# Running a block's output stages beside the next block's mixing stages in a hybrid decoder layer, with the setup's loads reordered

## The chip, the cores and the metric

The kernel runs on the 8 cores of one Trainium2 chip. Each core takes one of 8 prompts (2048 tokens) and 16 of 128 sample sequences (8 tokens each); there is no exchange between cores. The metric is the device time of one execution in microseconds, that of the slowest core.

## What is computed

One decoder layer. A projection of the normalised input feeds two groups: gated linear attention (GLA, 4 heads, chunks of 64 tokens with a state carried from chunk to chunk) and S5 (32 groups, each a diagonal complex state of 64, a linear recurrence over time). Both are normalised, joined, projected and added to the input; then a SwiGLU feed-forward part. Cut to what matters:

```python
h = rms_norm(x, g_pre_mix)
q, k, v, g, gk_lr, u = split(h @ w_in)
lg = log_sigmoid(gk_lr @ w_gk2 + b_gk) / 16
o_gla, S = gla_chunked(q / 8, k, v, lg, S, 64)
o_gla = rms_norm(o_gla, gla_norm) * silu(g)
y5 = gelu(s5_scan(u, ...) + d_skip * u)
y5 = rms_norm(y5 * sigmoid(y5 @ w_s5_glu), s5_norm)
x = x + rms_norm(concat([o_gla, y5]) @ w_o, g_post_mix)
f = (silu(h2 @ w_gate) * (h2 @ w_up)) @ w_down      # h2 = rms_norm(x, g_pre_ffn)
x = x + rms_norm(f, g_post_ffn)
```

The outputs are x for prompt and sample tokens and the final states.

## The kernel before, in words

The program records instructions for five engines in the order in which the Python code calls them (`Sched`, L37). Each engine runs its list in that order; a wait is put in where a buffer (`Buf`) was last written or is still read by another engine. So the order of the calls is the order on each engine, and nothing is rearranged later. PSUM has 8 banks: seven are handed out in turn (`pbank`, L222), the eighth holds GLA's output.

**Setup** (L272 to L565). Vectors are loaded by SP. Then come 35 small loads for the S5 tables (`log_dt`, `b_re`, `b_im` and 32 pieces of `c_re` and `c_im`), all with the buffer `b_tb` as their target, so that each waits for the one before; they stand alternately on SP's and ACT's queue (L401 to L411). Next are 20 weight loads with a cast (`load_cast`, L368) through three staging buffers on SP's queue, cast by ACT and DVE. GpSimd then builds row masks into `b_tb` (`range_col`, L419), and DVE computes the tables.

**Mixing** (L566 to L1008). The tokens are cut into blocks: 16 meta tokens, 128 sample tokens, then 8 prompt blocks of 256 tokens (two tiles of 128). A block passes six stages.

- A (L667): load, normalise and transpose each tile, then the projections (gate, `uT`, q, k, silu gate). 15 steps.
- B (L701): GLA for each tile in turn: k and v for the tile, the decay factors by exp and log, the attention product, two chunks with an update of the state `Sg` after each, the head norm, and the result into the lower half of `mixT`. For the sample block there are 16 short chunks, each with a state loaded and stored by SP.
- C (L815): S5's input products, evacuated by DVE and ACT in turn into `HL`.
- D (L853): the recurrence, on DVE: 8 x 5 steps inside the groups, then 8 groups of 5 steps that depend on each other, with a small copy on ACT after each group. At the end the carry states are cast into `Hpb`.
- E (L894): S5's output as a convolution from `uT` and `Hpb`, gelu, the gated product (GLU), the norm, and the result into the upper half of `mixT`.
- F (L936): for each tile the output projection `mixT @ w_o`, the norm, the residual, and the store to `x1_scratch`.

Stages A, B and D are generators. Every `yield` ends a step, and `merge` (L977) takes in each round a number of steps from each generator that is still alive: one of B, three of D, one of A of the next block. The loop over the blocks:

```python
for i, b in enumerate(blocks):
    stageC(b)
    gl = [(stageB(b), 1), (stageD(b), 3)]
    if i + 1 < nb:
        gl.append((stageA(blocks[i + 1]), 1))
    merge(gl)
    if b.need_out:
        stageE(b)
        stageF(b)
```

A prompt block's B has 30 steps: per tile three up to the attention product and one with it, four after each of two sets of state updates (one per head), and three for the norm and the result.

**Feed-forward** (L1008 to L1121) follows behind a barrier and is not touched.

The functions that the change touches:

Of the kernel before, what the change touches and what calls it, by code (L numbers as in the profile page):

```python
# [182 lines left out]
def build_nc():  # L183
# [196 lines left out]

    b_tb = Buf("tb")
# [200 lines left out]
    Hpb = AR.alloc([NCH, 16, 2], BF16); b_Hpb = Buf("Hpb")  # L582
# [33 lines left out]
    scP = AR.alloc([16, 16, 2], F32); scQ = AR.alloc([16, 16, 2], F32); b_sc = Buf("sc")  # L616
    h0in = yy.rearrange("p a b c -> p (a b c)")[0:16, :]; b_h0in = Buf("h0in")
# [27 lines left out]
    def mk_block(idx, kind, tiles, x1row0):  # L645
# [6 lines left out]
        b.uT = uTs[idx % 2]; b.b_uT = b_uTs[idx % 2]  # L652
# [48 lines left out]
    def stageB(b):  # L701
        kind, need_out, mty = b.kind, b.need_out, b.mty
        hT, b_hT, qT, b_qT, kT, b_kT = b.hT, b.b_hT, b.qT, b.b_qT, b.kT, b.b_kT
        sg, b_sg, gkT, b_gkT = b.sg, b.b_sg, b.gkT, b.b_gkT
        mb = mty["buf"]
        col = 0
        for ti, (src, ntok) in enumerate(b.tiles):
# [53 lines left out]
            if kind != "sample":  # L761
                for ci, (a, b_) in enumerate(chunks):
# [131 lines left out]
    def stageE(b):  # L894
        ntb, nch = b.ntb, b.nch
        uT, b_uT = b.uT, b.b_uT
        for ft in range(4):
            bk, bb_ = pbank()
            mms = []
            for s_ in range(T5):  # L900
# [12 lines left out]
                [b_uT, b_vec, bb_], [b_y5])  # L913
        yv = y5[:, :, 0:ntb]; gv = y5g[:, :, 0:ntb]; av = tA[:, :, 0:ntb]
        act(av, yv, AF.Square, [b_y5], [b_tA])
        ts("dve", av, av, 0.044715, 1.0, ALU.mult, ALU.add, [b_tA], [b_tA])
        tt("dve", av, av, yv, ALU.mult, [b_tA, b_y5], [b_tA])
        act(av, av, AF.Sigmoid, [b_tA], [b_tA], scale=2.0 * math.sqrt(2.0 / math.pi))
        tt("dve", gv, yv, av, ALU.mult, [b_tA, b_y5], [b_y5g])
        cp("act", y5gb[:, :, 0:ntb], gv, [b_y5g], [b_y5gb])  # L920
        for fo in range(4):
# [3 lines left out]
            act(tA[:, fo, 0:ntb], bk[:, 0:ntb], AF.Sigmoid, [bb_], [b_tA])  # L925
        tt("dve", gv, gv, av, ALU.mult, [b_tA, b_y5g], [b_y5g])
# [4 lines left out]
        S.op("dve", lambda e, o=tB[:, 0:ntb]: e.reciprocal(o, o), [b_tB], [b_tB])  # L931
        for fi in range(4):
            stt("dve", mixT[:, 4 + fi, 0:ntb], gv[:, fi, :], s5n[:, fi:fi + 1], tB[:, 0:ntb],
                ALU.mult, ALU.mult, [b_y5g, b_vec, b_tB], [b_mixT])

    def stageF(b):  # L936
        col = 0
        tAf = tA.rearrange("p a b -> p (a b)")
        junk = y5gb.rearrange("p a b -> p (a b)")
        for ti, (src, ntok) in enumerate(b.tiles):  # L940
# [24 lines left out]
            dma("sp", x1d[b.x1row0 + c0:b.x1row0 + c0 + ntok, :], X[0:ntok, :], [bX], [], bX)  # L965

# [202 lines left out]
```

How the kernel before makes its waits and increments, by code:

```python
                def body(eng):  # L132
                    for (waits, fn, inc) in self.ops[ename]:
                        for (k, v) in waits:
                            eng.wait_ge(sems[k], v)
                        if fn is not None:
                            ins = fn(eng)
                            ins.then_inc(sems[inc[0]], inc[1])
```

## Time and profile before

| | us |
|---|---|
| time, median of 2 runs | 2290.24 (2288.27 to 2292.22) |
| time of the profiled execution | 2291.68 |
| its span, slowest core (core 1) | 2290.1 |
| spans of the 8 cores | 2276.4 to 2290.1 |
| setup, up to the first block's load | 239.1 |
| mixing, up to the feed-forward part's first load | about 1414 |
| busy in the span: PE, DVE, ACT, GpSimd | 1282.6, 781.9, 675.9, 52.9 |

Times in the trace count from the span's start. PE is TensorE, PEld its weight loads, DVE the vector engine, ACT the scalar engine, POOL GpSimd, SPq and ACTq the queues that issue loads and stores. A line number is that of the instruction's call; where a helper records an operation (L241 and L239 for products, L253 for activations, L256, L260, L264 for DVE operations, L268 and L269 for copies, L278 for loads and stores) many places share one line, so shapes and the order of time tell them apart.

### The profile page before, as it was taken

How to read it: one execution, taken by the hardware profiler on the slowest of the kernel's cores; microseconds unless marked ns; L12 is line 12 of the kernel's file. 1: busy time of each engine (PE TensorE's matmuls, PEld its weight loads, DVE VectorE, ACT ScalarE, POOL GpSimd, SP SyncE). 2: the span in 40 equal slices, each digit the busy share in tenths (PEclk: the TensorE clock that was granted, in tenths of full speed). 3: DMA queues.
4: the chain of work that ended last, by engine and by line, in shares of the span. 5: the costliest groups of instructions: out<-in, count | busy, mean ns of one | idle time of the engine just before them, and what ended most of it. 6: DMA issues, size and time to landing. Idle time of an engine off the chain costs nothing.

```text
span 2290.1 us, 26084 instructions; the slowest of 8 cores (2276.4 to 2290.1 us)
## 1 busy us (share of the span) xinstructions
PE 1282.6 (56%) x8808; PEld 780.2 (34%) x8808; DVE 781.9 (34%) x1669; ACT 675.9 (30%) x1296; POOL 52.9 (2%) x146
## 2 busy tenths in 40 slices
PE   0004545025566465663655546453349779797996
PEld 0003444013434243442433425332114334343444
DVE  0064201122634435444463534536212222223122
ACT  0210213113335234252333424322231323224122
POOL 0320000000000000000000000000000000000000
PEclk9999857555677666776667767666669989898998
DMA  0520794411001010100101001010163301103011
GB/s 17 173 69 0 96 127 82 77 44 37 1 19 37 1 56 1 43 14 0 56 1 48 9 1 56 1 37 1 58 185 119 127 21 44 68 1 111 1 41 44
DMA packets 42533, 110.03 MB, mean 48 GB/s; under 512 B 10121, under 2 KB 18674, under 8 KB 40450
## 3 DMA queue, kind: packets, MB, share of 16 engines
q1 hardware_dynamic: 38098, 90.80, 12.5%
q0 software_dynamic: 1472, 17.30, 6.0%
q8 instruction: 72, 1.18, 0.2%
q10 hardware_dynamic: 2832, 0.26, 0.1%
q14 instruction: 59, 0.48, 0.1%
HBM read 105.31 MB, written 37.63 MB: 62 GB/s over the span
## 4 chain that ended last, share of the span: by engine, by line
PE 45%; DMA 15%; DVE 14%; ACT 14%; issue 9%; DVEq 1%; SPq 1%; ACTq 0%; POOL 0%; POOLq 0%
PE bank L241 39%; DVE arena L256 8%; PE bank L239 5%; ACT arena L253 5%; ACT arena L268 4%; DVE arena L264 3%; DMA arena<-xp 3%; DMA arena<-sgla 3%; DMA arena<-wd_bf 3%; DMA arena<-wu_bf 2%; ACT L253 2%; DVE arena L260 2%; DMA arena<-s_c_im 1%; DMA arena<-s_c_re 1%; DVE arena L269 1%
## 5 line engine op out<-in xcount | busy, mean ns | idle before, releaser
L241 PE MATMUL bank<-arena 128*128 128x512 bf16 (+13 forms) x7036 | 1140.4, 329 | 811.7 <-ACT arena L253 181.6
L241 PEld LDWEIGHTS bank<-arena 128*128 128x128 bf16 (+7 forms) x7036 | 685.8, 124 | 1257.9 <-issue 950.0
L256 DVE TENSOR_TENSOR arena<-arena 128x256 f32<-128x256 f32 (+7 forms) x824 | 355.8, 436 | 357.4 <-ACT arena L253 256.3
L253 ACT ACTIVATE arena<-bank 128x512 f32<-128x512 f32 (+7 forms) x355 | 171.0, 487 | 520.5 <-PE bank L241 504.7
L239 PE MATMUL bank<-arena 128*64 128x64 bf16 (+6 forms) x1772 | 145.8, 275 | 182.6 <-ACT arena L268 172.3
L239 PEld LDWEIGHTS bank<-arena 128*64 128x64 bf16 (+2 forms) x1772 | 94.8, 125 | 238.3 <-issue 225.8
L253 ACT ACTIVATE arena<-arena 128x1 f32<-128x1 f32 (+7 forms) x188 | 100.2, 533 | 250.6 <-DVE arena L264 108.0
L256 DVE TENSOR_TENSOR arena<-arena,bank 128x512 bf16<-128x512 f32 (+1 forms) x110 | 66.8, 607 | 284.1 <-PE bank L241 264.2
L264 DVE SCALAR_TENSOR_TENSOR arena<-arena,bank 64x128 f32<-64x128 f32 (+2 forms) x232 | 82.5, 355 | 211.2 <-PE bank L241 161.0
L253 ACT ACT_TABLE_LOAD x85 | 109.1, 1283 | 88.4 <-PE bank L241 58.7
L268 ACT CAST arena<-bank 64x256 bf16<-64x256 f32 (+7 forms) x166 | 70.1, 422 | 141.1 <-PE bank L241 139.2
L268 ACT CAST arena<-arena 64x512 bf16<-64x512 f32 (+3 forms) x75 | 61.6, 832 | 152.7 <-DMA arena<-sgla 98.0
L807 DVE RECIPROCAL arena<-arena 128x512 f32<-128x512 f32 x17 | 57.0, 3353 | 92.8 <-ACT arena L253 92.8
L260 DVE TENSOR_SCALAR arena<-bank,arena 128x128 bf16<-128x128 f32 (+2 forms) x108 | 38.9, 360 | 94.3 <-ACT arena L1068 60.2
L256 DVE TENSOR_TENSOR arena<-bank,arena 128x256 bf16<-128x256 f32 (+3 forms) x52 | 31.0, 596 | 112.2 <-ACT arena L253 68.7
L264 DVE SCALAR_TENSOR_TENSOR arena<-arena 64x512 bf16<-64x512 bf16 (+3 forms) x74 | 42.6, 576 | 70.1 <-ACT arena L253 64.9
L268 ACT COPY arena<-bank 128x256 f32<-128x256 f32 (+6 forms) x58 | 29.2, 504 | 104.7 <-DVE arena L269 79.0
L268 ACT COPY arena<-arena 128x32 f32<-128x32 f32 x74 | 16.1, 217 | 139.0 <-DVE arena L256 138.2
L269 DVE COPY arena<-bank 128x256 f32<-128x256 f32 (+5 forms) x51 | 24.3, 480 | 89.0 <-PE bank L241 69.8
L264 DVE SCALAR_TENSOR_TENSOR arena<-bank,arena 128x512 f32<-128x512 f32 x68 | 51.0, 750 | 7.7 <-DVE arena L1102 0.5
L260 DVE TENSOR_SCALAR arena<-arena 128x256 f32<-128x256 f32 (+6 forms) x35 | 15.9, 454 | 90.0 <-ACT arena L377 70.7
L1068 ACT ACTIVATE arena<-bank,arena 128x128 bf16<-128x128 f32 x68 | 24.9, 366 | 47.0 <-DVE arena L260 47.0
(29 smaller groups left out, 213.5 us busy)
## 6 DMA issues: line engine op xcount, KB each, us to landing
arena<-x_scratch SPq DMA_DIRECT2D x34, 512.0 KB, 3.9
arena<-xp SPq DMA_DIRECT2D x32, 512.0 KB, 4.2
x_scratch<-arena SPq DMA_DIRECT2D x17, 512.0 KB, 2.9
arena<-w_in SPq DMA_DIRECT2D x8, 1032.0 KB, 8.3
yp<-arena SPq DMA_DIRECT2D x16, 512.0 KB, 2.9
wg_bf<-w_gate POOLq DMA_DIRECT2D x8, 704.0 KB, 13.0
wu_bf<-w_up POOLq DMA_DIRECT2D x8, 704.0 KB, 12.8
wd_bf<-w_down POOLq DMA_DIRECT2D x22, 256.0 KB, 4.1
```

The lines of the kernel that those rows point to most:

```text
L239: ins = e.matmul(o, lhsT=l, rhs=r, start=st, stop=sp_, skip_group_check=True)
L241: ins = e.matmul(o, lhsT=l, rhs=r, start=st, stop=sp_)
L253: return S.op("act", lambda e: e.activation(out, in_, func, **kw), reads, writes)
L256: return S.op(eng, lambda e: e.tensor_tensor(out, a, b, op), reads, writes)
L260: return S.op(eng, lambda e: e.tensor_scalar(out, a, s1, None, op0), reads, writes)
L264: return S.op(eng, lambda e: e.scalar_tensor_tensor(out, in0, sc, in1, op0, op1), reads, writes)
L268: return S.op("act", lambda e: e.copy(out, in_), reads, writes)
L269: return S.op(eng, lambda e: e.tensor_copy(out, in_), reads, writes)
L807: S.op("dve", lambda e, o=rst[:, :, 0:ntok]: e.reciprocal(o, o), [b_rst], [b_rst])
L1068: m_=gpf_col[:, kt_:kt_ + 1]: e.mul(o, i_, m_), [bb_, b_gcol], [b_h2T])
```

## The change

Stages E and F become generators too (14 steps for a prompt block: four of the convolution, two of gelu, four of GLU, the norm, the last pass, and one per tile of F). They are chained into `stageEF`, and the previous block's `stageEF` is added, with weight 1, to the merge of the current block. Only the last block's E and F stand alone. B gives one `yield` after a set of state updates where it gave four, so a prompt block's B has 18 steps. `uT` has three copies, `mixT` and `Hpb` two. To make room, the sample block's state buffers `S0`, `S1` and `S0b` lie on `tA`, `y5gb` and `tB`, with one copy of `S1` and `S0b`. In the setup the weight loads are called ahead of the small loads, and all small loads are issued by ACT.

```diff
+    for kt in range(8):
+        load_cast(win[:, kt, :], b_win, w_in[kt * 128:(kt + 1) * 128, :], DIN, gpm_col[:, kt:kt + 1])
...
-    dma("sp", ldt_all, log_dt.partition_broadcast(128), [], [b_tb], b_tb)
-    dma("sp", Bre, b_re.rearrange("(r p) j -> p r j", p=128), [], [b_tb], b_tb)
+    dma("act", ldt_all, log_dt.partition_broadcast(128), [], [b_tb], b_tb)
+    dma("act", Bre, b_re.rearrange("(r p) j -> p r j", p=128), [], [b_tb], b_tb)
...
-                dma("sp" if blk == 0 else "act", cin[prl * 16:(prl + 1) * 16, blk, :].rearrange("p (g n) -> p g n", g=2),
+                dma("act", cin[prl * 16:(prl + 1) * 16, blk, :].rearrange("p (g n) -> p g n", g=2),
...
-    uTs = [AR.alloc([4, BT], BF16) for _ in range(2)]; b_uTs = [Buf("uT0"), Buf("uT1")]
-    mixT = AR.alloc([8, BT], BF16); b_mixT = Buf("mixT")
+    uTs = [AR.alloc([4, BT], BF16) for _ in range(3)]; b_uTs = [Buf("uT0"), Buf("uT1"), Buf("uT2")]
+    mixTs = [AR.alloc([8, BT], BF16) for _ in range(2)]; b_mixTs = [Buf("mixT0"), Buf("mixT1")]
...
+    S0 = [tAf64[:, 0:512].rearrange("p (a b) -> p a b", a=4), tAf64[:, 512:1024].rearrange("p (a b) -> p a b", a=4)]
+    b_S0 = [b_tA, b_tA]
...
+    S1 = [S1x, S1x]; b_S1 = [b_y5gb, b_y5gb]
...
                     for h in range(4):
                         stt("dve", Sg[:, h, :], Sg[:, h, :], ebl[:, h, ci:ci + 1], bks[0:64, h * 128:(h + 1) * 128],
                             ALU.mult, ALU.add, [b_Sg, b_ebl, bbs], [b_Sg])
-                        yield
+                    yield
...
             stt("dve", y5[:, ft, 0:ntb], uT[:, ft, 0:ntb], dsk[:, ft:ft + 1], bk[:, 0:ntb], ALU.mult, ALU.add,
                 [b_uT, b_vec, bb_], [b_y5])
+            yield
...
+    def stageEF(b):
+        yield from stageE(b)
+        yield from stageF(b)
+
     run_all(stageA(blocks[0]))
+    prev = None
     for i, b in enumerate(blocks):
         stageC(b)
         gl = [(stageB(b), 1), (stageD(b), 3)]
         if i + 1 < nb:
             gl.append((stageA(blocks[i + 1]), 1))
+        if prev is not None:
+            gl.append((stageEF(prev), 1))
         merge(gl)
-        if b.need_out:
-            stageE(b)
-            stageF(b)
+        prev = b if b.need_out else None
+        if i == nb - 1:
+            run_all(stageEF(b))
```

Three places show what the new order does. The first is PE in rounds 2 and 3 of a prompt block: decay products of B (64x2, 64x128), transposes of A's second tile (128x128), the gate projection of A (16x256). Before:

```order
L241 MATMUL bank<-arena 64x2 x4
L241 MATMUL bank<-arena 64x128 x4
L241 MATMUL bank<-arena 128x128 x8
L241 MATMUL bank<-arena 16x256 x8
L241 MATMUL bank<-arena 128x128 x4
```

and now:

```order
L241 MATMUL bank<-arena 64x2 x4
L241 MATMUL bank<-arena 64x128 x4
L241 MATMUL bank<-arena 128x128 x8
L239 MATMUL bank<-arena 128x64
L239 MATMUL bank<-arena 64x64 x8
L239 MATMUL bank<-arena 128x64 x2
L239 MATMUL bank<-arena 64x64 x8
L239 MATMUL bank<-arena 128x64 x3
L239 MATMUL bank<-arena 64x64 x8
L239 MATMUL bank<-arena 128x64 x4
L239 MATMUL bank<-arena 64x64 x8
L241 MATMUL bank<-arena 16x256 x8
```

A quarter of the convolution of the previous block (L239, 42 products) stands between A's transposes and the next projection.

The second is DVE at the end of a block, up to B's last reciprocal and behind it: state updates of B (64x128 from a bank), passes of D (128x256 and 128x128), B's last passes (128x512 from a bank, 128x4x128). Before:

```order
L264 SCALAR_TENSOR_TENSOR arena<-arena,bank 64x128
L256 TENSOR_TENSOR arena<-arena 128x128
L256 TENSOR_TENSOR arena<-arena 128x256 x2
L264 SCALAR_TENSOR_TENSOR arena<-arena,bank 64x128
L256 TENSOR_TENSOR arena<-arena 128x256
L256 TENSOR_TENSOR arena<-arena 128x128 x2
L264 SCALAR_TENSOR_TENSOR arena<-arena,bank 64x128
L256 TENSOR_TENSOR arena<-arena 128x256 x2
L807 RECIPROCAL arena<-arena 128x512
L256 TENSOR_TENSOR arena<-bank,arena 128x512
L264 SCALAR_TENSOR_TENSOR arena<-arena 128x4x128
```

and now:

```order
L264 SCALAR_TENSOR_TENSOR arena<-arena,bank 64x128 x4
L256 TENSOR_TENSOR arena<-arena 128x128
L256 TENSOR_TENSOR arena<-arena 128x256 x2
L814 RECIPROCAL arena<-arena 128x512
L256 TENSOR_TENSOR arena<-arena 128x256
L256 TENSOR_TENSOR arena<-arena 128x128 x2
L256 TENSOR_TENSOR arena<-bank,arena 128x512
L256 TENSOR_TENSOR arena<-arena 128x256 x3
L264 SCALAR_TENSOR_TENSOR arena<-arena 128x4x128
L256 TENSOR_TENSOR arena<-arena 128x128 x2
L256 TENSOR_TENSOR arena<-arena 128x256 x3
L256 TENSOR_TENSOR arena<-arena 128x128 x2
```

Before, D's last pass stood ahead of the last reciprocal; now 35 passes of D stand behind it.

The third is ACT in the setup: small loads (`s_log_dt`, `s_b_re`, `s_b_im`, `s_c_re`, `s_c_im`), casts of the weights (128x2064, 128x512, 128x1024) and the first table activation (128x16). Before:

```order
L278 DMA arena<-s_b_im 128x16x16
L278 DMA arena<-s_c_re 16x2x64 x8
L278 DMA arena<-s_c_im 16x2x64 x8
L377 ACTIVATE arena<-arena 128x2064 x5
L268 CAST arena<-arena 128x512 x3
L268 CAST arena<-arena 128x1024 x5
L253 ACTIVATE arena<-arena 128x16
```

and now:

```order
L377 ACTIVATE arena<-arena 128x2064 x5
L268 CAST arena<-arena 128x512 x3
L268 CAST arena<-arena 128x1024 x5
L278 DMA arena<-s_log_dt 128x32
L278 DMA arena<-s_b_re 128x16x16
L278 DMA arena<-s_b_im 128x16x16
L278 DMA arena<-s_c_re 16x2x64 x16
L278 DMA arena<-s_c_im 16x2x64 x16
L253 ACTIVATE arena<-arena 128x16
```

All 35 small loads stand behind ACT's last weight cast.

## Rows read from the trace of the kernel before

**Rows 1.** Chain of waits, casts of the carry states: start us, us, what.

```profile
630.43 2.41 ACT arena L268 x2
...
1465.95 2.41 ACT arena L268 x2
1591.54 2.41 ACT arena L268 x2
```

**Rows 2.** Busy time by stage: stretch, length, then busy us (instructions) per engine.

```profile
692.00:733.00 41.00, 26.52 (x177) 19.57 (x175) 17.78 (x50) 20.04 (x41) 0.00 (x0) 0.70 0.08 27
733.00:773.00 40.00, 14.61 (x88) 10.04 (x88) 24.27 (x59) 15.86 (x32) 0.00 (x0) 0.60 0.00 1
773.00:811.00 38.00, 18.94 (x193) 11.79 (x194) 14.68 (x16) 11.05 (x14) 0.00 (x0) 0.68 0.00 0
811.00:820.00 9.00, 9.00 (x31) 3.56 (x31) 1.07 (x3) 2.36 (x7) 0.00 (x0) 0.73 0.01 3
820.00:833.00 13.00, 12.70 (x145) 9.85 (x144) 7.10 (x11) 2.78 (x6) 0.00 (x0) 0.74 0.51 167
```

The engines are PE, PEld, DVE, ACT and POOL; the last three numbers are the granted TensorE clock, the DMA share and GB/s.

**Rows 3.** Order of time, one prompt block: casts of V, first state update.

```profile
693.61 0.59 ACT L268 CAST arena<-bank 128x512 bf16<-128x512 f32 x1 [0.44 <-PE bank L241]
...
717.61 0.34 DVE L264 SCALAR_TENSOR_TENSOR arena<-arena,bank 64x128 f32<-64x128 f32 x1 [1.49 <-PE bank L241]
...
741.54 0.59 ACT L268 CAST arena<-bank 128x512 bf16<-128x512 f32 x1 [1.76 <-PE bank L241]
...
833.57 0.62 ACT L268 CAST arena<-bank 128x512 bf16<-128x512 f32 x1
```

Columns: start us, us, engine, line, operation, tiles and shapes, count; in brackets the idle time before and what ended it.

**Rows 4.** Order of time, tile 1's head norm in stage B.

```profile
772.70 0.58 ACT L253 ACTIVATE arena<-bank 128x512 bf16<-128x512 f32 x1
...
776.18 3.35 DVE L807 RECIPROCAL arena<-arena 128x512 f32<-128x512 f32 x1 [6.32 <-ACT arena L253]
```

**Rows 5.** Order of time, stage E: convolution, table load, sigmoid, gated product.

```profile
773.81 13.90 PE L239 MATMUL bank<-arena 128*128 128x64 bf16 x168
...
791.74 1.28 ACT L253 ACT_TABLE_LOAD   x1 [2.20 <-DVE arena L256]
793.03 1.06 ACT L253 ACTIVATE arena<-arena 128x1024 f32<-128x1024 f32 x1
...
801.08 1.23 DVE L256 TENSOR_TENSOR arena<-arena 128x1024 f32<-128x1024 f32 x1 [5.67 <-ACT arena L253]
```

**Rows 6.** Order of time, stage F: first product, first tile's residual.

```profile
810.92 13.40 PE L241 MATMUL bank<-arena 128*128 128x512 bf16 x96 [6.20 <-DVE arena L264]
...
820.93 1.29 DVE L256 TENSOR_TENSOR arena<-arena 128x1024 f32<-128x1024 f32 x2 [0.17 <-DVE arena L264]
```

**Rows 7.** Order of time, stage D: ACT's copies after two of the groups.

```profile
757.60 0.22 ACT L268 COPY arena<-arena 128x32 f32<-128x32 f32 x1 [2.55 <-DVE arena L256]
...
760.41 0.22 ACT L268 COPY arena<-arena 128x32 f32<-128x32 f32 x1 [2.59 <-DVE arena L256]
```

**Rows 8.** Order of time, stage C: the first evacuation.

```profile
828.38 0.58 DVE L269 COPY arena<-bank 128x256 f32<-128x256 f32 x1
```

**Rows 9.** Order of time, setup.

```profile
14.52 0.35 SPq L278 DMA_DIRECT2D arena<-g_post_mix  x1
...
17.51 0.35 SPq L278 DMA_DIRECT2D arena<-s_log_dt  x1
...
76.11 23.47 SPq L278 DMA_DIRECT2D arena<-w_in  x8
...
86.26 0.10 POOL L272 MEMSET arena<- 128x1 f32 x1 [82.30 <-DMA arena<-s_c_im]
...
101.01 2.77 POOL L272 MEMSET arena<- 128x16 f32 x13
...
132.33 0.43 DVE L269 COPY arena<-arena 64x16 f32<-64x16 f32 x2
```

**Rows 10.** Loads and stores: the sample block's state stores, KB, us to landing.

```profile
glas<-arena SPq DMA_DIRECT2D x16, 128.0 KB, 2.5
```

More of the change, by code:

```diff
@@ L379, in load_cast @@
             ts(eng, dst, st_[:, 0:ncols], scale_col, None, ALU.mult, None, [bst, b_gcol], [b_dst])
+    for kt in range(8):
+        load_cast(win[:, kt, :], b_win, w_in[kt * 128:(kt + 1) * 128, :], DIN, gpm_col[:, kt:kt + 1])
+    for kt in range(4):
+        load_cast(wglu[:, kt, :], b_wglu, w_glu[kt * 128:(kt + 1) * 128, :], 512)
+    for kt in range(8):
+        load_cast(wo[:, kt, :], b_wo, w_o[kt * 128:(kt + 1) * 128, :], D)
     b_tb = Buf("tb")
@@ L578, in build_nc @@
     hTs = [AR.alloc([8, BT], BF16) for _ in range(2)]; b_hTs = [Buf("hT0"), Buf("hT1")]
-    uTs = [AR.alloc([4, BT], BF16) for _ in range(2)]; b_uTs = [Buf("uT0"), Buf("uT1")]
-    mixT = AR.alloc([8, BT], BF16); b_mixT = Buf("mixT")
+    uTs = [AR.alloc([4, BT], BF16) for _ in range(3)]; b_uTs = [Buf("uT0"), Buf("uT1"), Buf("uT2")]
+    mixTs = [AR.alloc([8, BT], BF16) for _ in range(2)]; b_mixTs = [Buf("mixT0"), Buf("mixT1")]
     HL = AR.alloc([72 * 32], F32); b_HL = Buf("HL")
-    Hpb = AR.alloc([NCH, 16, 2], BF16); b_Hpb = Buf("Hpb")
+    Hpbs = [AR.alloc([NCH, 16, 2], BF16) for _ in range(2)]; b_Hpbs = [Buf("Hpb0"), Buf("Hpb1")]
     xt = [AR.alloc([D], F32) for _ in range(2)]; b_xt = [Buf("xt0"), Buf("xt1")]
@@ L616, in build_nc @@
     scP = AR.alloc([16, 16, 2], F32); scQ = AR.alloc([16, 16, 2], F32); b_sc = Buf("sc")
+    tAf64 = tA.rearrange("p a b -> p (a b)")[0:64, :]
+    S0 = [tAf64[:, 0:512].rearrange("p (a b) -> p a b", a=4), tAf64[:, 512:1024].rearrange("p (a b) -> p a b", a=4)]
+    b_S0 = [b_tA, b_tA]
+    S1x = y5gb.rearrange("p a b -> p (a b)")[0:64, :].bitcast(F32).rearrange("p (a b) -> p a b", a=4)
+    S1 = [S1x, S1x]; b_S1 = [b_y5gb, b_y5gb]
+    S0bx = tB[0:64, :].bitcast(BF16).rearrange("p (a b) -> p a b", a=4)
+    S0b = [S0bx, S0bx]; b_S0b = [b_tB, b_tB]
     h0in = yy.rearrange("p a b c -> p (a b c)")[0:16, :]; b_h0in = Buf("h0in")
@@ L651, in mk_block @@
         b.mty = masks["s" if kind == "sample" else "p"]
-        b.uT = uTs[idx % 2]; b.b_uT = b_uTs[idx % 2]
+        b.uT = uTs[idx % 3]; b.b_uT = b_uTs[idx % 3]
+        b.mixT = mixTs[idx % 2]; b.b_mixT = b_mixTs[idx % 2]
+        b.Hpb = Hpbs[idx % 2]; b.b_Hpb = b_Hpbs[idx % 2]
         b.hT = hTs[idx % 2]; b.b_hT = b_hTs[idx % 2]
@@ L704, in stageB @@
         sg, b_sg, gkT, b_gkT = b.sg, b.b_sg, b.gkT, b.b_gkT
+        mixT, b_mixT = b.mixT, b.b_mixT
         mb = mty["buf"]
@@ L854, in stageD @@
         G, L, HLv = b.G, b.L, b.HLv
+        Hpb, b_Hpb = b.Hpb, b.b_Hpb
         eng = "dve"
@@ L895, in stageE @@
         ntb, nch = b.ntb, b.nch
+        Hpb, b_Hpb, mixT, b_mixT = b.Hpb, b.b_Hpb, b.mixT, b.b_mixT
         uT, b_uT = b.uT, b.b_uT
@@ L913, in stageE @@
                 [b_uT, b_vec, bb_], [b_y5])
+            yield
         yv = y5[:, :, 0:ntb]; gv = y5g[:, :, 0:ntb]; av = tA[:, :, 0:ntb]
@@ L917, in stageE @@
         tt("dve", av, av, yv, ALU.mult, [b_tA, b_y5], [b_tA])
+        yield
         act(av, av, AF.Sigmoid, [b_tA], [b_tA], scale=2.0 * math.sqrt(2.0 / math.pi))
@@ L920, in stageE @@
         cp("act", y5gb[:, :, 0:ntb], gv, [b_y5g], [b_y5gb])
+        yield
         for fo in range(4):
@@ L925, in stageE @@
             act(tA[:, fo, 0:ntb], bk[:, 0:ntb], AF.Sigmoid, [bb_], [b_tA])
+            yield
         tt("dve", gv, gv, av, ALU.mult, [b_tA, b_y5g], [b_y5g])
@@ L931, in stageE @@
         S.op("dve", lambda e, o=tB[:, 0:ntb]: e.reciprocal(o, o), [b_tB], [b_tB])
+        yield
         for fi in range(4):
@@ L934, in stageE @@
                 ALU.mult, ALU.mult, [b_y5g, b_vec, b_tB], [b_mixT])
+        yield
     def stageF(b):
+        mixT, b_mixT = b.mixT, b.b_mixT
         col = 0
```

11 lines of the change are left out of this document (1 added, 10 removed).

## Prediction

> **What bounds the kernel now.** I read the chain of waits first, then busy time by stage, then the order of time inside one prompt block. The chain has one landmark in each block, the cast of the carry states (`Hpb`), which ends stage D and which stage E needs. From block 2 to block 8 there are six intervals, 1465.95 - 630.43 = 835.5 us, so 139.25 us a prompt block; the last block, which has no stage A beside it, took 125.6 [rows 1]. Eight prompt blocks are the part that the change addresses.
>
> The stage windows of one block show that no engine fills it: PE is busy 81.8 of 141 us, DVE 64.9, ACT 52.1, and the granted clock is between 0.60 and 0.74 in every stage, so TensorE is at 1.2 GHz for much of it [rows 2]. The block is bound by a chain of short instructions that pass from PE to ACT to DVE and back. I cut it at three instructions: the cast of V for tile 0 (693.61), the same for tile 1 (741.54), the end of tile 1's reciprocal (776.18 + 3.35 = 779.53) and the next block's tile 0 (833.57) [rows 3, 4]. The pieces are 47.9, 38.0 and 54.0 us, together 140.0. The third holds E, F and C and is what looks removable.
>
> **What the merge does to a block.** The merge gives one step of B, three of D, one of A and now one of EF per round, and each engine runs its instructions in that order. B has 18 rounds now (30 before: one pause in place of four after each set of state updates), A 15, EF 14, D 27. So EF lies wholly beside rounds 1 to 14, and each of its steps stands on its engine ahead of the next round's step of B. The question is what of it fits into B's waits. In t = us from tile 0's cast of V:
>
> Rounds 1 to 4 took 717.61 - 693.61 = 24.0 before [rows 3]. Each now has a quarter of the convolution, 13.90 / 4 = 3.5 us [rows 5], on PE. PE cannot take it during B's wait for exp and log, because A's transposes, which wait for ACT, are ahead of it, and B's next product is behind it. Bounds: nothing (all in waits) to 4 x 4.0 (the slow clock throughout). I take 11.4, near the upper end, since only the fourth step finds PE otherwise free. t = 35.4.
>
> Rounds 5 to 9 are the rest of tile 0. On their chain (an ACT pass over 1024 columns at 1.1 and a DVE pass at 1.2 by [rows 5], half-size ones about half, ACT's cast of 512 columns 0.6 by [rows 3]): two sets of state updates 2 x 4 x 0.34 = 2.7 [rows 3], gelu's two DVE passes 2.0, its sigmoid with the table load 2.3, the product 1.2 and the cast 1.0, the cast of the state 0.6, the normalisation 776.18 + 3.35 - 772.70 = 6.8 [rows 4], the two last passes 1.5, four rounds of D at three passes of 0.4 (2.5 a group of five with its hop, below) = 4.9. Sum 23.0, of which 1.4 overlap: 21.6. Then two groups of A's and one of GLU's products stand ahead of tile 1's V: 3.8. t = 60.8, against 47.9.
>
> Rounds 10 to 16 are tile 1 up to its reciprocal. From V to EF's second gate product 12.4 (B's exp chain, A's products, a D round); the norm of E 810.92 - 801.08 = 9.8 [rows 5, 6] with B's pass 0.8 and a D round 1.2: 11.7; first tile of F 820.93 + 1.29 - 810.92 = 11.3 [rows 6] and 1.3 because A's silu now sits before its square root and the table is loaded again; second tile of F, whose products run under the first one's tail, 8.5; state updates and cast 2.0; reciprocal chain 6.8. Sum 54.0, against 38.0. t = 114.8.
>
> What is late next is stage D. Its last 35 steps (seven groups of five) come after B's last reciprocal. A group takes 760.41 - 757.60 = 2.8, or 2.5 without the state update in it [rows 7]; 7 x 2.5 and B's two last passes 1.4 make 18.9. Before, they ran under B's tile 1. Then two copies 0.5, the cast of the carry states 1.8 (the 2.41 of [rows 1] less the state's cast in the same row), and C's eight evacuations 833.57 - 828.38 = 5.2 [rows 3, 8], which alternate between DVE and ACT and cannot start earlier; C's own products move under D's tail for nothing. With hops, 26.6, against 54.0.
>
> The period: 60.8 + 54.0 + 26.6 = 141.4, 1.5 more than this block had, 2.2 more than the mean. EF's time is not hidden but handed to the first two pieces, and what is saved of it is spent on D's uncovered tail.
>
> **Table loads.** A period has 8 now; by the order of functions on ACT it will have 14. A load took 1.28 us and the activation began 0.01 us after it [rows 5]. Of 6 more (0 to 7.7 us on the path) I count the two in F, 2.6, both above. The Trainium skill (ScalarE: Activation LUTs, What ACT_TABLE_LOAD costs) gives 1283 ns plus a drain of about 1380 ns for each switch; the row shows the first and, with ACT idle before it, no drain. By that rule each of the two would cost 1.4 more, an estimate of 144 us for the period; the sum goes by the row.
>
> **Setup.** The weight loads go ahead of the 35 small table loads, and all of the latter go to ACT's queue, behind ACT's casts of the weights. Each waits for the one before. Before: small loads from 17.51 to 86.26 (68.7), then weights from 76.11 to the first table operation at 132.33 (56.2), with GpSimd's row masks, which wait for the last small load, under them from 86.26 to 101.01 + 2.77 = 103.78 (17.5). Now: weights from 14.52 + 0.35 = 14.9 to 71.1, small loads to 139.8, masks uncovered to 157.3. That is 25 us late, and nothing in the table work behind it gets shorter [rows 9]. Bounds: 0, if the small loads ran beside the weights after all, to 28.
>
> **The rest.** In the sample block the state buffers lie on `tA`, `y5gb` and `tB`, one instead of two for the new state. I take nothing: SP issues each store ahead of the next load in both programs, and the store's 2.5 us [rows 10] run beside that load. Without this cover it is 16 x 2.5 = 40 us. More copies of `uT`, `mixT` and `Hpb` are free in time.
>
> **Sum.** Blocks 3 to 8: 6 x 2.2 = 13. Block 2: nothing (the sample's EF is shorter on both sides of the comparison). Block 9, without A: by the same rounds 117 against 125.6, so -9. Setup +25. Together +29 on the profiled execution's 2291.68 us, 2321; its time is 1.4 above the median, so 2319.
>
> **Rivals.** *EF hides in PE's idle time.* PE is idle 59 of 141 us [rows 2], and EF is independent of B. If the first two pieces stayed at 85.9 and only D's tail and C remained, a period would be 85.9 + 26.6 = 112.5: 7 x -26.7, -20 for block 9, +25, which gives 2110. Against it: the order within a round is fixed, and E's steps stand behind A's waits. It takes a period under 133 to be faster by 2%. Chance 0.2, which takes in all results below 2244.
>
> *TensorE stays at 1.2 GHz.* My rounds have convolution, A's products and the second F tile partly at 2.4 GHz, as now, when stages E, F and C run PE for 14 us without a gap. Chopped into pieces of 1 to 4 us with waits between, they may never get it: four steps of 3.5 become 4.0, 16 + 16 products of A and V's product some 4 us more, F's second tile some 3 (half of the first tile's products), about 10 together, an estimate from halved and whole durations. A period of 151, 7 x 10 more: 2390, the same place as the forecast's but slower. It decides from a period of 144.6 on. The clock of 0.60 in the stretch with short bursts (733 to 773) speaks for it, the denser PE of rounds 3 to 5 against it. Chance 0.2.
>
> *The setup loss is smaller,* because GpSimd or the small loads go faster alone: 2294 at best; within the forecast.
>
> **How the numbers follow.** Forecast 2319, with a period between 136 and 146 and so 2275 to 2355 as its own range: 0.6. A measurement of this kernel tells 2% (46 us) from no change. Of the 0.6, 0.13 lie above 2336. So faster 0.2, same 0.47, slower 0.33. The range leaves out the ends of both rivals: 2215 to 2395.
>
> **What would show it.** The first table operation near 157 us and GpSimd's first mask near 140; casts of the carry states 141 apart; some 20 us at each block's end with only DVE passes and ACT's small copies; 14 table loads a block; PE's convolution steps followed at once by B's products. It is wrong if the casts come under 133 apart, which would mean that a round's EF step runs inside B's waits, or if D's tail runs beside B.

## The result, and the profile after

The changed kernel takes 2305.32 us (median of 43 runs), the kernel before 2294.82 us (42 runs, taken beside them). The ratio is 1.0035, with a 95% interval of 1.0023 to 1.0048: slower by 8 us, where 29 were forecast. The medians take in executions in a slower state, which the ratio leaves out, so they lie 10.5 us apart. The profiled execution took 2298.01 us, its slowest core a span of 2296.2 us, against 2291.68 and 2290.1 before. Part 1 of the page of the changed kernel:

```profile
PE 1270.1 (55%) x8808; PEld 765.2 (33%) x8808; DVE 789.8 (34%) x1669; ACT 724.2 (32%) x1338; POOL 50.1 (2%) x146
...
L253 ACT ACT_TABLE_LOAD x127 | 162.9, 1283 | 107.3 <-PE bank L241 86.9
```

There are 127 table loads where the page of before has 85: 42 more, six for each of seven prompt blocks, 14 a block as forecast.

**Where the time went, block by block.** The casts of the carry states after the change (ACT in order of time; start, us), which answer to [rows 1]:

```profile
658.88 1.89 ACT L268 CAST arena<-arena 128x2048 bf16<-128x2048 f32 x1
...
1488.82 1.89 ACT L268 CAST arena<-arena 128x2048 bf16<-128x2048 f32 x1
...
1600.64 1.89 ACT L268 CAST arena<-arena 128x2048 bf16<-128x2048 f32 x1
```

Six intervals in 829.9 us, 138.3 each, against 139.25 before. The sum over the span of 2290.1 us before:

| stretch | forecast | measured | from |
|---|---|---|---|
| setup, to the load of the meta tile | +25 | +18.9 | 239.14 to 258.06 |
| sample block, to its last state store | 0 | +2.4 | 509.14 to 530.47, less 18.9 |
| block 2, to its cast of the carry states | 0 | +7.1 | 630.43 to 658.88, less 21.3 |
| blocks 3 to 8 | +13 | -5.6 | 835.5 to 829.9 |
| block 9 | -9 | -13.8 | 1591.54 - 1465.95 = 125.6 to 111.8 |
| the rest (last E and F, FFN) | 0 | -2.9 | what is left |
| span | +29 | +6.1 | 2290.1 to 2296.2 |

The table follows core 1, the slowest in both profiled executions. Over all eight cores the mean of that period (six intervals) went from 139.2 to 138.9 us.

**One block.** The same cut as in [rows 3, 4], in order of time after the change: cast of V for tile 0, first state update, cast of V for tile 1, tile 1's reciprocal, stage D's last groups (ACT's copies), the cast of the carry states, the next block's tile 0.

```profile
803.38 0.62 ACT L268 CAST arena<-bank 128x512 bf16<-128x512 f32 x1
...
835.77 1.67 DVE L264 SCALAR_TENSOR_TENSOR arena<-arena,bank 64x128 f32<-64x128 f32 x4 [0.39 <-PE bank L241]
...
859.55 0.59 ACT L268 CAST arena<-bank 128x512 bf16<-128x512 f32 x1 [2.16 <-PE bank L241]
...
912.60 3.35 DVE L814 RECIPROCAL arena<-arena 128x512 f32<-128x512 f32 x1 [3.03 <-ACT arena L268]
...
918.58 0.22 ACT L268 COPY arena<-arena 128x32 f32<-128x32 f32 x1 [5.97 <-DVE arena L256]
921.80 0.22 ACT L268 COPY arena<-arena 128x32 f32<-128x32 f32 x1 [3.01 <-DVE arena L256]
...
936.38 1.89 ACT L268 CAST arena<-arena 128x2048 bf16<-128x2048 f32 x1
...
943.51 0.62 ACT L268 CAST arena<-bank 128x512 bf16<-128x512 f32 x1
944.15 1.28 ACT L253 ACT_TABLE_LOAD   x1
945.45 0.38 ACT L253 ACTIVATE arena<-bank 128x256 f32<-128x256 f32 x1
```

The pieces are 56.2 (859.55 - 803.38), 56.4 (to 912.60 + 3.35 = 915.95) and 27.6 us, together 140.1, where before had 47.9 + 38.0 + 54.0. The third piece shows stage D standing alone: one copy of ACT every 2.8 to 3.2 us, and nothing else on ACT, until the cast of the carry states.

**Setup**, which answers to [rows 9] (all engines, in order of time):

```profile
70.95 0.39 ACTq L278 DMA_DIRECT2D arena<-s_log_dt  x1
...
131.66 0.10 POOL L272 MEMSET arena<- 128x1 f32 x1 [127.69 <-DMA arena<-s_c_im]
...
147.32 0.49 DVE L269 COPY arena<-arena 64x16 f32<-64x16 f32 x2 [76.45 <-POOL arena L272]
...
168.26 4.01 DVE L269 COPY arena<-arena 128x128 f32<-128x128 f32 x2
...
258.06 0.33 SPq L278 DMA_DIRECT2D arena<-meta  x1
```

The 35 small loads now begin when the weight casts are done (70.95) and take 60.7 us, the masks 15.7, and the first table operation is at 147.32, 15.0 us later than before. The two copies at 168.26 took 0.56 us before:

```profile
152.71 0.56 DVE L269 COPY arena<-arena 128x128 f32<-128x128 f32 x2
```

### The profile page after: what moved, and what is told of

Same layout as the page of the kernel before. It is cut to its first block, busy times and chain, and to the rows that moved or that the text cites. A ratio compares the mean times of both kernels' runs of the same rounds, so it can differ in the third digit from the quotient of the medians.

```text
span 2296.2 us, 26078 instructions; the slowest of 8 cores (2286.6 to 2296.2 us)
## 1 busy us (share of the span) xinstructions
PE 1270.1 (55%) x8808; PEld 765.2 (33%) x8808; DVE 789.8 (34%) x1669; ACT 724.2 (32%) x1338; POOL 50.1 (2%) x146
## 4 chain that ended last, share of the span: by engine, by line
PE 40%; DVE 16%; DMA 15%; ACT 15%; issue 11%; DVEq 1%; SPq 1%; POOL 1%; ACTq 0%; POOLq 0%
PE bank L241 35%; DVE arena L256 8%; PE bank L239 5%; ACT arena L253 5%; DVE arena L264 4%; ACT arena L268 4%; ACT L253 3%; DMA arena<-sgla 3%; DMA arena<-wd_bf 3%; DMA arena<-wu_bf 2%; DVE arena L260 2%; DMA arena<-xp 2%; DVE arena L269 1%; DMA arena<-w_in 1%; DMA arena<-s_c_im 1%
## 5 line engine op out<-in xcount | busy, mean ns | idle before, releaser
L241 PE MATMUL bank<-arena 128*128 128x512 bf16 (+14 forms) x7036 | 1136.5, 327 | 847.1 <-ACT arena L253 297.9
L241 PEld LDWEIGHTS bank<-arena 128*128 128x128 bf16 (+7 forms) x7036 | 673.9, 123 | 1292.8 <-issue 976.6
L239 PE MATMUL bank<-arena 128*64 128x64 bf16 (+6 forms) x1772 | 143.0, 272 | 166.3 <-ACT arena L268 166.3
L253 ACT ACT_TABLE_LOAD x127 | 162.9, 1283 | 107.3 <-PE bank L241 86.9
L253 ACT ACTIVATE arena<-arena 128x1 f32<-128x1 f32 (+6 forms) x188 | 100.2, 533 | 240.0 <-DVE arena L269 79.3
L239 PEld LDWEIGHTS bank<-arena 128*64 128x64 bf16 (+2 forms) x1772 | 92.3, 124 | 224.9 <-issue 211.8
L268 ACT CAST arena<-bank 128x512 bf16<-128x512 f32 (+7 forms) x166 | 69.5, 424 | 178.3 <-PE bank L241 175.7
L268 ACT CAST arena<-arena 64x512 bf16<-64x512 f32 (+2 forms) x75 | 61.5, 830 | 114.1 <-DMA arena<-sgla 76.0
L268 ACT COPY arena<-bank 128x256 f32<-128x256 f32 (+6 forms) x58 | 28.9, 498 | 80.3 <-DVE arena L269 41.1
L269 DVE COPY arena<-arena 64x64 f32<-64x64 f32 (+3 forms) x22 | 7.7, 352 | 78.4 <-POOL arena L272 76.5
## 6 DMA issues: line engine op xcount, KB each, us to landing
wg_bf<-w_gate POOLq DMA_DIRECT2D x8, 704.0 KB, 12.9
```

Source lines behind the costliest of these rows:

```text
L239: ins = e.matmul(o, lhsT=l, rhs=r, start=st, stop=sp_, skip_group_check=True)
L241: ins = e.matmul(o, lhsT=l, rhs=r, start=st, stop=sp_)
L253: return S.op("act", lambda e: e.activation(out, in_, func, **kw), reads, writes)
L268: return S.op("act", lambda e: e.copy(out, in_), reads, writes)
L269: return S.op(eng, lambda e: e.tensor_copy(out, in_), reads, writes)
```

## The experiments

The change has three parts: the output stages in the next block's rounds (the pipelining), one pause in place of four behind each set of state updates (the yields), and the order and queue of the setup's loads. Four runs undo one part or press one cost; four more complete the parts alone and try a faster version; three ask what was left. All ratios are to the kernel before.

**1. Setup put back.** The 20 weight casts go behind the small loads again, and these onto two queues:

```
-    dma("act", ldt_all, log_dt.partition_broadcast(128), [], [b_tb], b_tb)
+    dma("sp", ldt_all, log_dt.partition_broadcast(128), [], [b_tb], b_tb)
...
-                dma("act", cin[...], cv[prl][:, blk], [], [b_tb], b_tb)
+                dma("sp" if blk == 0 else "act", cin[...], cv[prl][:, blk], [], [b_tb], b_tb)
+    for kt in range(8):
+        load_cast(win[:, kt, :], b_win, ...)
```

> The changed kernel with only its setup put back: weight casts behind the small loads again, these loads on two queues again; the pipelining stays. Theory: the later start of the state tables (239.14 to 258.06 us for the load of the meta tile, +18.9) passes to the end in full and is all that the change loses, so this kernel is about 19 us faster than the changed one (ratio to it 0.992, profiled span about 2277) and about 10 us faster than the kernel before. Rival: the setup's delay lies beside other work and comes back in the sample block, so this is within 5 us of the changed kernel.

Measured: 2302.65 us, 1.0021 (1.0000 to 1.0042), 3 us less than the changed kernel, which the intervals don't tell from nothing. The rival's number, but not its reason. The spans of two cores (with the granted clock) show it:

```profile
core 1: 2298.1 us, clock 0.758
...
core 4: 2273.1 us, clock 0.771
```

The mean of the eight spans fell by 10.9 us, from 2291.9 to 2281.0 (by 7.4 over all executions that the ratios rest on), as a setup that loads the meta tile 15.5 us earlier (242.59) should make it. The slowest core did not follow: behind the setup its blocks took up to 4.3 us longer than core 4's (block 9, 114.6 against 110.3), at a lower granted clock (0.63 against 0.66). The time is that of the slowest of eight cores, and a prompt block with the same work took these two cores between 137.6 us (clock 0.70) and 141.5 us (0.66). What decides that was not found.

**2. Yields put back** (meta and prompt blocks):

```
                         stt("dve", Sg[:, h, :], ...)
-                    yield
+                        yield
```

> The changed kernel with the yield behind each of the four state updates of a chunk put back for the meta and prompt blocks, so that a prompt block's tile 0 lasts as many rounds as before and stage D's last rounds lie beside tile 1 again. Theory: a round of tile 0 is limited by the engines that stages B, A, D and E/F share, so the work that leaves the tail joins the rounds of tile 0 and 1; the period of a block moves by under 5 us (138.3 now), the time by under 40 us either way. Rival: the uncovered tail of stage D (from the last state update of tile 1 to the next block's first cast of V, 27.6 us now) is the whole of what keeps the pipelining from paying: then a period falls by some 17 to 20 us and the time by 135 to 160 us, to about 2150.

Measured: 2218.2 us, 0.9651 (0.9603 to 0.9699), and the period fell from 138.3 to (1399.21 - 640.29) / 6 = 126.5 us. My expectation (under 40 us) was wrong, and the rival's 135 to 160 too much: 88 us went. The first and the last cast of that period, and one block between them, in order of time:

```profile
640.29 2.41 ACT L268 CAST arena<-arena 128x2048 bf16<-128x2048 f32 x2
...
783.96 0.59 ACT L268 CAST arena<-bank 128x512 bf16<-128x512 f32 x1
...
865.50 0.58 ACT L268 CAST arena<-bank 128x512 bf16<-128x512 f32 x1
...
894.32 2.41 ACT L268 CAST arena<-arena 128x2048 bf16<-128x2048 f32 x2
...
900.12 3.35 DVE L814 RECIPROCAL arena<-arena 128x512 f32<-128x512 f32 x1 [6.32 <-ACT arena L253]
...
910.60 0.61 ACT L268 CAST arena<-bank 128x512 bf16<-128x512 f32 x1
...
1399.21 2.41 ACT L268 CAST arena<-arena 128x2048 bf16<-128x2048 f32 x2
```

The pieces are 81.5, 38.0 and 7.1 us. Stage D ends (894.32) ahead of tile 1's reciprocal again, so the last piece lost 20.5 us; tile 0 took 25.4 more than in the changed kernel, since all 14 output steps now stand in its rounds, and tile 1 18.4 less. Of the 20.5 us that stage D stood alone, the rounds gave back 6.9 and no more. This kernel also has fewer table loads, 110 on its page and 2 in tile 1 where the changed kernel has 10; how much of tile 1's 18.4 us is theirs was not separated.

**3. Stage D at six steps a round** (in the changed kernel):

```
-        gl = [(stageB(b), 1), (stageD(b), 3)]
+        gl = [(stageB(b), 1), (stageD(b), 6)]
```

> The changed kernel with stage D advanced six steps in a round and not three, so that it ends about round 14 and no longer behind tile 1. Theory: the tail falls from 27.6 to about 8 us, but the same DVE, ScalarE and TensorE work then lies in rounds 5 to 14, which lengthen by 8 to 14 us a block; net about -8 us for each of 8 blocks, some 60 us less (about 2240). Rival A (the tail is pure loss): -20 us a block, about 160 us less (2140). Rival B (the rounds are limited by the shared engines, zero sum): within 15 us of the changed kernel.

Measured: 2261.64 us, 0.9840 (0.9821 to 0.9859), 45 us less: the direction of the theory, three quarters of its size. The windows of its three pieces (stretch, length, busy us of PE, PEld, DVE, ACT, POOL, then granted clock, DMA share, GB/s):

```profile
798.80:861.60 62.80, 38.08 (x334) 25.81 (x334) 32.98 (x75) 26.02 (x48) 0.00 (x0) 0.73 0.03 9
861.60:924.30 62.70, 33.57 (x239) 21.76 (x240) 29.31 (x58) 29.85 (x53) 0.00 (x0) 0.70 0.13 43
924.30:931.90 7.60, 7.45 (x60) 4.77 (x58) 3.75 (x7) 2.36 (x5) 0.00 (x0) 0.55 0.00 0
```

The tail is gone (27.6 to 7.6), and 12.9 of the 20 us stand in the rounds instead (125.5 against 112.6). Covered by four pauses a set, the same steps cost the rounds 6.9; packed six to a round, 12.9. So it seems not enough that stage D ends early: its steps must lie where the other stages wait. That is a reading and not shown by this run alone, since the output steps lie otherwise in run 2 (all in tile 0).

**4. The convolution left out** but for one tap:

```
-                for tau in range(s_ + 1):
+                for tau in range(1):
...
-                for prl in range(4):
-                    ...
```

> The changed kernel with the products of the convolution and of the carried state left out of stage E, but for one tap (4 of the 42 products of each of its four steps; so the S5 output is incomplete): TensorE has about 44 us less work in a block's four steps of some 3.3 to 3.9 us each (13.9 us in all). Theory: these steps lie on the path of tile 0 between the first state updates, so their time leaves it nearly whole: about 8 us of each of 7 blocks and 12 of the last one, which stands alone, some 70 to 80 us less. Rival: they were hidden in TensorE's idle time, and only the last block's, which stands alone, is saved: about 12 us less.

Measured: 2232.55 us, 0.9710 (0.9690 to 0.9730), 75 us less, as the theory had it. The stretch from the first convolution step to the first state update, in the changed kernel, then in this one, by windows as above:

```profile
812.20:835.80 23.60, 19.33 (x229) 13.13 (x227) 6.99 (x17) 7.33 (x15) 0.00 (x0) 0.86 0.07 23
```

```profile
793.80:809.90 16.10, 11.19 (x77) 8.26 (x75) 7.09 (x17) 7.32 (x15) 0.00 (x0) 0.52 0.09 33
```

and PE in order of time, again the changed kernel first:

```profile
812.24 3.93 PE L239 MATMUL bank<-arena 128*128 128x64 bf16 x42
815.98 1.52 PE L241 MATMUL bank<-arena 128*64 128x2 f32 x16
...
827.02 3.33 PE L239 MATMUL bank<-arena 128*128 128x64 bf16 x42
830.28 1.37 PE L241 MATMUL bank<-arena 64*128 64x128 bf16 x12
```

```profile
793.83 0.63 PE L239 MATMUL bank<-arena 128*128 128x64 bf16 x4
794.39 2.82 PE L241 MATMUL bank<-arena 128*64 128x2 f32 x16
...
805.91 2.43 PE L241 MATMUL bank<-arena 64*128 64x128 bf16 x12
```

Four steps of 3.3 to 3.9 us keep PE busy for 15.00 us, what is left of them for 3.15 (the 44 us of the expectation are a slip). The 11.85 us between them lengthen the stretch by only 7.5. Hardly any of the difference was hidden in waits: PE is idle for 4.27 us of the first stretch (23.60 - 19.33) and for 4.91 of the second. The rest is the clock: with the convolution 0.86 is granted in this stretch, without it 0.52, which is 1.2 GHz nearly throughout. The products behind the steps, B's and A's own, take 1.52 and 1.37 us in place of 2.82 and 2.43, and all of PE's other work 4.33 (19.33 - 15.00) in place of 8.04 (11.19 - 3.15). The added work lifts the clock for its neighbours.

**5. The yields alone,** in the kernel before (the edit of run 2 the other way, sample block included):

> The kernel before with only one part of the change: one yield behind the four state updates of a chunk in place of one behind each, for the prompt, meta and sample blocks; no pipelining, old setup. Theory (the fewer yields are a loss of their own, some 12 us a block, as between the changed kernel, period 138.3, and the one with the yields put back, 126.3): stage D no longer ends beside tile 1, some 20 us of it stand alone ahead of stage E, the rounds give back 7 to 9; period 139 to about 151, the time about +90 (near 2385). Rival: the loss exists only with the output stages in the same rounds; without them the shorter tiles give back what the tail costs, and the time stays within 20 us of before.

Measured: 2392.91 us, 1.0407 (1.0355 to 1.0459), +93: the theory, and the rival fell. One block of it, in order of time:

```profile
862.24 0.59 ACT L268 CAST arena<-bank 128x512 bf16<-128x512 f32 x1
...
903.34 0.59 ACT L268 CAST arena<-bank 128x512 bf16<-128x512 f32 x1 [2.29 <-PE bank L241]
...
929.02 3.35 DVE L807 RECIPROCAL arena<-arena 128x512 f32<-128x512 f32 x1 [3.14 <-ACT arena L268]
...
952.81 1.89 ACT L268 CAST arena<-arena 128x2048 bf16<-128x2048 f32 x1
...
1015.00 0.59 ACT L268 CAST arena<-bank 128x512 bf16<-128x512 f32 x1 [0.24 <-PE bank L241]
```

Pieces of 41.1, 29.0 and 82.6 us against 47.9, 38.0 and 54.0 before [rows 3, 4]: the tiles are 15.8 us shorter, and the last piece, with 20.4 us of stage D alone (932.37 to 952.81) ahead of stage E, is 28.6 longer.

**6. The new setup alone,** in the kernel before (the edit of run 1 the other way):

> The kernel before with only the changed setup (weight casts ahead of the small loads, all of these on one queue). Theory: the load of the meta tile comes 19 us later and everything behind it as well: +19 us on the median core, about 2312. Rival: the later start shifts the stretches in which TensorE's clock is granted, and the slowest core, which sets the time, gains or loses more than the shift itself (put back alone, the setup gave the changed kernel's cores between 0 and 20 us, and its slowest core nothing): anything between -5 and +30.

Measured: 2315.11 us, 1.0084 (1.0052 to 1.0117), +19: the theory.

**7. The pipelining alone** (runs 1 and 2 together):

> The pipelining alone: the changed kernel with the four yields of the meta and prompt blocks and the setup both put back. Theory: the two add, about 19 us less than with the yields alone (2218 median, 2207 in its profiled run), so some 2190 to 2200. Rival: as in the run with the setup alone put back, the slowest core keeps nothing of it: within 5 us of the yields alone.

Measured: 2190.39 us, 0.9546 (0.9520 to 0.9573). Near the theory: by the ratios the setup is worth 24 us here (17 between the two profiled executions), and the pipelining 104 us on its own. The three parts alone (the sample block's pauses are in the first two), -4.54%, +4.07% and +0.84%, come to +0.37% as a sum and +0.18% as a product; the whole change measured +0.35%.

**8. A faster version:** yields back, and the small loads unchained and first on ACT's queue:

```
-    dma("act", Bre, b_re.rearrange("(r p) j -> p r j", p=128), [], [b_tb], b_tb)
+    dma("act", Bre, b_re.rearrange("(r p) j -> p r j", p=128), [], [], b_tb)
...
-                    cv[prl][:, blk], [], [b_tb], b_tb)
+                    cv[prl][:, blk], [], [b_tb] if (csrc is c_im and prl == 7 and blk == 1) else [], b_tb)
+    for kt in range(8):
+        load_cast(win[:, kt, :], b_win, ...)
```

> A try for a faster version: yields put back, and the 35 small loads of the setup issued first on ScalarE's queue and without the wait of each for the one before (they write different places; only the last one marks the table buffer as written). Theory: this chain is all that separates the end of the weight casts (70.95 us) from the masks, so the masks and tables start some 55 to 65 us earlier and the meta tile's load with them: about 2155. Rival: behind it the setup waits for VectorE's casts and the large loads instead, and at most 20 us come back (2190 to 2200).

Measured: 2131.69 us, 0.9290 (0.9262 to 0.9319), below both kernels. In order of time:

```profile
33.74 0.10 POOL L272 MEMSET arena<- 128x1 f32 x1 [29.78 <-DMA arena<-s_c_im]
...
65.62 10.95 POOL L272 MEMSET arena<- 128x8192 bf16 x3
68.73 6.10 DVE L269 CAST arena<-arena 128x1024 bf16<-128x1024 f32 x1 [5.80 <-DMA arena<-w_o]
...
79.08 0.43 DVE L269 COPY arena<-arena 64x16 f32<-64x16 f32 x2
...
185.89 0.33 SPq L278 DMA_DIRECT2D arena<-meta  x1
```

More than the theory expected: the masks start at 33.74 and not at 131.66; now the weight casts are what the tables wait for, the first table step comes 68 us earlier than in the changed kernel and the load of the meta tile 72. The wait of each small load for the one before served nothing, since they write different places. This run takes that wait away and puts the small loads ahead of the weight casts at once; what each of the two is worth alone was not measured.

**9. Silu left out of the output gate,** in the changed kernel:

```
-                act(sg[:, h, 0:ntb], bk[:, 0:ntb], AF.Silu, [bb_], [b_sg])
+                cp("act", sg[:, h, 0:ntb], bk[:, 0:ntb], [bb_], [b_sg])
```

> The changed kernel with the Silu of the output gate in stage A replaced by a plain copy (this function is left out). Silu stands between the Sqrt and Sigmoid of stages B, E and F on ScalarE, so six of a block's 14 table loads of 1.28 us go (three for Silu, three to come back), 7.7 us of ScalarE time, all in tile 1. Theory (the prediction's term: of the extra loads some 2.6 us a block lie on the path): about -20 us, at most -25. Rival: the loads of tile 1 stand in a chain with TensorE and VectorE, nothing covers them, and nearly all of it is saved: -55 to -62 us.

Measured: 2270.3 us, 0.9883 (0.9829 to 0.9937), 35 us less (about 22 to 48 by the intervals), between the two. Its page:

```profile
L253 ACT ACT_TABLE_LOAD x84 | 107.8, 1283 | 66.5 <-PE bank L241 50.9
```

43 loads fewer are 55.2 us of ACT, so some 0.6 (0.4 to 0.9) of a table load in tile 1 stands on the path, where the prediction had taken 2.6 of 7.7, 0.34. Tile 1 itself takes 50.0 us in place of 54.4, each the mean of six blocks: 4.3 of the 7.7.

**10. GpSimd's memsets first,** on top of run 8:

```
+    memset("pool", CAT.rearrange("p a b c d -> p (a b c d)"), 0.0, [b_CAT])
+    memset("pool", bbpad_re.rearrange("p a b -> p (a b)"), 0.0, [b_bbpad])
+    memset("pool", bbpad_im.rearrange("p a b -> p (a b)"), 0.0, [b_bbpad])
     cp("dve", are, bk0[:, 64:80], [bb0], [b_tb])
```

> The version with the yields back and the small loads unchained, with GpSimd's three large memsets (10.6 to 10.9 us) issued at GpSimd's start and not beside VectorE's casts and table steps. Theory: a VectorE instruction beside such a memset is slowed by it (a cast of 128x1024 took 6.10 us there and 0.69 elsewhere), so this cast falls to 0.69 us, the last cast and the first table step (79.08 us) come about 5 us earlier, and the time falls by about 5 us. Rival: the long cast is a wait for something else (its load) that the profile counts as busy: it stays long, and nothing moves.

Measured: 2129.13 us, 0.9264 (0.9203 to 0.9325): 2.6 us less than run 8, which their intervals don't tell from nothing. The rows do tell the two theories apart:

```profile
3.92 10.59 POOL L272 MEMSET arena<- 128x8192 bf16 x3
...
67.80 0.69 DVE L269 CAST arena<-arena 128x1024 bf16<-128x1024 f32 x1 [5.19 <-DMA arena<-w_o]
73.20 0.69 DVE L269 CAST arena<-arena 128x1024 bf16<-128x1024 f32 x1 [4.71 <-DMA arena<-w_o]
73.81 0.43 DVE L269 COPY arena<-arena 64x16 f32<-64x16 f32 x2
```

The cast of 6.10 us takes 0.69, and the first table step is at 73.81, 5.3 us earlier, as expected.

**11. Stage F later,** on top of run 10:

```
+            for _ in range(4):
+                yield
             i = xt_i[0] % 2
```

> As the run before, with four empty rounds ahead of each of stage F's two tiles, so that stage F lies beside tile 1 (38 us) and no longer in the last rounds of tile 0 (81.5 us). Theory: a round's time is the sum of its parts that wait for each other, so the work only changes its tile: the period stays within 3 us of 126.3, the time within 25. Rival: tile 0's end is crowded (14 output steps and the next block's gate steps in 15 rounds) and tile 1 has room: the period falls by 5 to 10 us, the time by 40 to 80.

Measured: 2152.36 us, 0.9365 (0.9304 to 0.9425), 23 us more than run 10; on the slowest core the period is (1345.59 - 565.96) / 6 = 129.9 us, against (1321.02 - 554.12) / 6 = 127.8 in run 10. The rival fell, and the theory nearly holds: the work changes its tile. Tile 0 takes 71.2 us (81.2 to 84.4 in run 10), tile 1 49.4 to 50.4 (38.0 to 38.6) and the last piece 8.4 to 9.2 (7.0 to 8.1). Table loads are not what it costs, since it has 84, 26 fewer than run 10. Which wait it meets there was not traced.

## Why the prediction was right or wrong

**Right: the mechanism.** The output stages were not hidden but handed to the two tiles, and what was saved of them was spent on stage D's uncovered tail. Tail and evacuations were forecast at 26.6 us and took 27.6; "14 table loads a block" holds; the convolution steps are followed at once by other products on PE, B's or A's (812.24 + 3.93 against 815.98); the three pieces of one block sum to 140.1 where 141.4 were forecast and 140.0 stood before. The sample block's state loop was put at nothing, and its stores stand 9.1 to 10.0 and then 7.3 to 8.4 us apart in the changed kernel, 9.1 to 9.8 and 7.4 to 7.8 before. The parts alone show how large the cancelled terms are: 104 us won, 93 lost again by the yields, 19 by the setup. That the tail is the price of the yields and not of the pipelining the prediction says only in passing ("before, they ran under B's tile 1"); the runs make it the main finding.

**Wrong: the size,** +29 against +8. The steps that failed:

- *"I take 11.4, near the upper end"* (convolution in rounds 1 to 4). Measured 8.4 (9.0 in the mean of six blocks): the first state update comes 32.4 us after the cast of V (24.0 before), 35.4 forecast. I had left the products behind the steps at the durations they had before, at the lower clock; run 4 shows that the convolution raises it. This is the largest single error of the period: -3.0, where 141.4 and 140.1 differ by 1.3 in all. Rounds 5 to 9 took 23.8 in place of 25.4, tile 1 56.4 in place of 54.0, the tail 1.0 more; that the sums of this block come so near is in part luck.
- *The period against the mean.* The block that I worked out is a long one in both kernels (140.0 and 140.1 against means of 139.25 and 138.3). I set its sum against the mean; like with like, it gives +1.4 a block and not +2.2. In the mean of six blocks of core 1 the pieces are 56.7, 54.4 and 27.4 us, where 60.8, 54.0 and 26.6 were forecast: tile 0 is the term that was too large, by 4.1 us, 2.5 of them in rounds 1 to 4. So 6 x 2.2 = +13 became -5.6.
- *"Small loads to 139.8, masks uncovered to 157.3"* (setup, +25). On one queue the 35 loads took 60.7 us, not the 68.7 of [rows 9], and the masks 15.7, not 17.5: +15.0 at the first table operation. Of a further 3.9 up to the load of the meta tile, 3.5 came from two DVE copies (168.26; 4.01 us against 0.56) that now meet GpSimd's memsets. Together 18.9.
- *"Block 2: nothing."* Its cast of the carry states came 7.1 us later. With the tail, that cast moved from beside tile 1 to the end of the block, so the landmark itself moved within it. That this is all of the 7.1 was not shown. Block 9, which closes the same account, is 13.8 shorter where 9 were forecast.
- *Of six more table loads "I count the two in F, 2.6".* Run 9 puts the six that go with Silu at some 0.6 each, 4.3 us a block; they are not all the same six that came in. Since tile 1 as a whole took 54.4 us in the mean where 54.0 were forecast, another of its terms was too large; which one stays open. The rule cited with it (the Trainium skill, ScalarE: Activation LUTs, What ACT_TABLE_LOAD costs), a drain besides the 1283 ns, would have made the forecast worse: in the block above, a load stands directly behind a cast (943.51 + 0.62 = 944.13, 944.15) and the next activation at 945.45, so load and both gaps are 1.32 us there.

**The rivals.** *EF hides in PE's idle time* (112.5 a period, 2110): right in a small part. Of the 11.85 us of the convolution that run 4 left out, 0.6 ran in PE's idle time (3.7 came back through the clock), and of the 46.9 us that the last piece loses between the kernel before and run 2, 33.6 reappear in tile 0. With the yields back the period is 126.5, under the 133 that this rival named as its mark. *TensorE stays at 1.2 GHz* fell: the stretch with the convolution is granted 0.86, the same stretch before (702.0 to 717.6) 0.50:

```profile
702.00:717.60 15.60, 10.00 (x63) 7.10 (x61) 5.12 (x12) 7.41 (x15) 0.00 (x0) 0.50 0.10 34
```

*The setup loss is smaller* came about, by 6 us.

## What to carry to other kernels

A change that moves stages in a hand-made order should be taken apart before it is judged: here one part won 104 us and a one-line edit of the pauses lost 93 of them, and the total showed neither. Where stages advance in rounds, a pause is cover: count how many rounds each stage needs and which stage is left alone when the others run out. And one buffer name for 35 places made small loads wait for each other without need: freed of that and put first on one queue, they took 59 us off the kernel with the pipelining alone (runs 7 and 8), over half of what the pipelining is worth.

## What the runs showed of the hardware

- **A GpSimd memset stops a DVE cast or copy.** A cast of 128x1024 took 6.10 us beside the memsets of run 8 and 0.69 without them (run 10); two copies of 128x128 took 4.01 in the changed kernel and 0.56 before. The Trainium skill (SBUF — State Buffer, Who interferes with whom) has the rule that copies and casts in a two-port mode and GpSimd share a pair of ports and that the later one blocks for the whole instruction of the other; the trace agrees: the memset of 128x8192 takes 6.92 us and the two of 128x2048 1.8 to 2.2 each, and each of the two copies (2.09 and 1.82) took about as long as one of the latter. It shows one thing more: the cast of run 8 began at 68.73, inside the first memset, and did not come free when that ended (72.54) but 0.55 us after the end of the second (74.28), which had started later than the cast. In the kernel before, the cast of 4.98 us at 122.84 ended 0.55 us after the second memset as well.
- **Added matrix work can pay for part of itself** through the granted clock: 0.86 against 0.52 in the stretch of run 4, where PE's other work took 4.33 us in place of 8.04, so that 11.85 us of products cost 7.5.
- **The slowest core can hide a gain.** In the profiled execution of run 1 the spans lay between 2271.7 and 2298.1 us, with clocks of 0.758 to 0.771; a setup 15 us earlier moved their mean by 10.9 us and the time by 3, while the same setup was worth 19 and 24 us in runs 6 and 7.
